# Odd layer of a two-layer trunk: inverse steps placed between projection tiles, keys first, norms folded into scalars

## The diff under test

Tiles of keys come first, then queries, values and the gate z. The input norm's factor per token is no longer applied to the input: the projection starts on x times the norm's gain, and VectorE multiplies each projected tile by the factor. The gate matmuls read x itself with weights that hold the gain. Keys and queries are no longer multiplied by their norms: the key norm goes into columns of scalars (kcol, vcol, ncol), the query norm into the output norm's epsilon. The decay matrix is one difference per chunk, with absolute value and exponential, and masks are multiplied on GpSimd. The inverse's steps are issued between projection tiles on all engines, single steps in tiles 13 to 23 and two per tile from 24 on. The intermediate y takes two buffers in place of five and lies in the space of the second output weight, which is loaded after the inverse. The third feed-forward block, too, starts from the residual tile by tile.

```diff
-OD_TILES = [t for a in (24, 8, 10, 26, 12, 14, 28, 0, 2, 4, 6, 16, 18, 20, 22, 30) for t in (a, a + 1)]
+OD_TILES = [t for a in (8, 10, 12, 14, 0, 2, 4, 6, 16, 18, 20, 22, 24, 26, 28, 30) for t in (a, a + 1)]
+N_CONV = 24
...
# SyncE
+            sp.wait_ge(o["u_pe"], 5 * NCH)
             load_dn(DN_OD + 1)
...
# TensorE
             def odd():
-                for l in range(16):
-                    project_in(GU_OD + l, 2 * l, h_lo_odd, None)
...
-                key_products(range(1, NCH))
-                first_inverse()
-                value_rows(range(4))
-                for level in range(5):
-                    double_inverse(level)
-                value_rows((4,))
+                gates()
+                for t in range(N_OD):
+                    project_odd(t)
+                    if t == 0:
+                        norm(NORM_OD)
...
+                    if 9 <= t < 14:
+                        key_products(t - 9)
+                    if 12 <= t < 17:
+                        first_inverse(t - 12)
+                    if t == 13:
+                        inverse_y(0)
+                    if 14 <= t < N_CONV:
+                        inverse_y(t - 13)
+                        inverse_tu(t - 14)
+                    if t in (17, 18):
+                        head_sums_odd(t - 15)
+                    if 19 <= t < N_CONV:
+                        query_products(t - 19)
...
+                    if t >= N_CONV:
+                        for m in (10 + 2 * (t - N_CONV), 11 + 2 * (t - N_CONV)):
+                            if m < 24:
+                                inverse_y(m + 1)
+                            if m < 25:
+                                inverse_tu(m)
...
-                    for part, h in ((0, h_hi), (1, h_lo_odd)):
-                        ins = mm(bank(4, T)[0:40, :], wab[:, k, :], h[:, k, :].bitcast(F32),
+                    pe.wait_ge(x_upd, X_OD - KT + k + 3)
+                    ins = mm(bank(4, T)[0:40, :], wab[:, k, :], xT[:, k, :], start=(k == 0), stop=(k == KT - 1))
...
-            def key_rstd(g):
...
-                    ins = mm(PS[:, 2048 + u * P:2048 + (u + 1) * P], hcol[:, g, u:u + 1].to_broadcast([P, P]),
-                             ident[:, :], start=True, stop=True)
...
# ScalarE
+                for t in range(N_OD):
+                    if t + 2 < N_OD:
+                        split_mix(GU_OD + t // 2 + 1, t + 2, (0,))
+                    if 1 <= t <= N_CONV:
+                        silu_tanh(t - 1)
+                    if t + 2 < N_OD:
+                        split_mix(GU_OD + t // 2 + 1, t + 2, (1,))
...
+                    if t < N_CONV:
+                        halo_tap(t)
...
+                    if 13 <= t < N_CONV:
+                        y_out(t - 13)
...
# VectorE
-                def unit_heads(g_):
...
-                    stt(c_, c_, scale, PS[:, 2048:2048 + 4 * T], ALU.mult, ALU.mult).then_inc(o["kq_ready"], 1)
...
+                def scale(t):
+                    ve.wait_ge((gu_half, gu_done)[t % 2], GU_OD + t // 2 + 1)
+                    raw = padded(odd_bank(t))[:, :, HALO:]
+                    by_token = rstd.rearrange("p (c t) -> p c t", t=CH)
+                    if t < N_CONV:
+                        tt(raw, raw, by_token, ALU.mult).then_inc(o["scaled"], 1)
...
+                for t in range(N_OD):
+                    scale(t)
+                    if 1 <= t <= N_CONV:
+                        silu(t - 1)
+                    if t < N_CONV:
+                        conv(t)
...
+                    if 14 <= t < N_CONV:
+                        update(t - 14)
...
+                    if t >= N_CONV:
+                        for m in (10 + 2 * (t - N_CONV), 11 + 2 * (t - N_CONV)):
+                            if m < 25:
+                                update(m)
...
-            norm(NORM_OD, C_MIX + 8, h32_odd, h_lo_odd)
             odd()
```

More of the change, by code:

```diff
@@ L265, in build @@
         dm_at = n
+        wab = view(RB, n, KT, 40)
         Dm = view(RB, n, NCH, C_PAIRS, P); n += 2560
@@ L638, in odd_bank_free, with project_odd @@
             def odd_bank_free(t):
-                if OD_TILES[t] < 24:
-                    return o["silu"], CONV_AT.index(t) + 1
-                return o["z_evac"], sum(tile_ >= 24 for tile_ in OD_TILES[:t + 1])
+                if t < N_CONV + 2:
+                    return o["silu"], t - 3
+                return o["z_evac"], t - N_CONV - 1
+            def project_odd(t):
+                n, j = GU_OD + t // 2, t % 2
+                if t == 0:
+                    pe.wait_ge(o["odd_open"], 1)
+                if t >= 4:
+                    pe.wait_ge(*odd_bank_free(t))
+                out = padded(odd_bank(t))[:, :, HALO:]
+                for k in range(KT):
+                    if k % 4 == 0:
+                        pe.wait_ge(mix_lo, mix_halves(n) + 2 * j + k // 4 + 1)
+                    if t == 0:
+                        pe.wait_ge(h_ready, KT * NORM_OD + k + 1)
+                    w_hi, w_lo = (w_mix[:, j, part, k * P:(k + 1) * P] for part in range(2))
+                    mm(out, w_hi, h_hi[:, k, :], start=(k == 0), stop=False)
+                    mm(out, w_hi, h_lo[:, k, :], start=False, stop=False)
+                    ins = mm(out, w_lo, h_hi[:, k, :], start=False, stop=(k == KT - 1))
+                    if k == 3:
+                        ins.then_inc(mix_half, 1)
+                ins.then_inc((gu_half, gu_done)[j], 1)
             def project_in(n, t, h_lo_, evac):
                 for j in range(2):
-                    if n < GU_OD and t + j >= 4:
+                    if t + j >= 4:
                         pe.wait_ge(evac, t + j - 3)
[L649 to L652, removed]
                     for k in range(KT):
@@ L957, in odd @@
+                    if t == 31:
+                        value_rows(3)
+                        value_rows(4)
                 recurrence()
@@ L989, in gate_rows, with head_sums_odd @@
                 ins.then_inc(o["row_pe"], 1)
[L991 to L1002, removed]
-            def key_rstd(g):
-                pe.wait_ge(o["rstd"], g + 1)
+            def head_sums_odd(g):
                 if g == 0:
@@ new lines, in head_sums_odd, with key_products @@
+                ins.then_inc(o["sum"], 1)
+            def key_products(c):
+                if c == 0:
+                    pe.wait_ge(o["silu"], 8)
+                else:
+                    pe.wait_ge(o["kk_used"], c)
+                    pe.wait_ge(o["kt_evac"], c)
+                for p in range(C_PAIRS):
+                    mm(bank(5)[:, p * P:(p + 1) * P], kv[:, p, c, :], kv[:, p, c, :], start=True, stop=True)
+                    ins = tr(bank(6)[:, p * P:(p + 1) * P], kv[:, p, c, :], ident[:, :])
+                ins.then_inc(o["kk_pe"], 1)
@@ new lines, in query_products, with first_inverse @@
+            def query_products(c):
+                if c == 0:
+                    pe.wait_ge(o["recip"], 4)
+                    pe.wait_ge(o["silu"], 16)
+                else:
+                    pe.wait_ge(o["kk_used"], NCH + c)
+                for p in range(C_PAIRS):
+                    ins = mm(bank(5)[:, p * P:(p + 1) * P], kv[:, p, c, :], qv[:, p, c, :], start=True, stop=True)
+                ins.then_inc(o["kk_pe"], 1)
+            def first_inverse(c):
+                pe.wait_ge(o["t1"], c + 1)
+                if c == 0:
+                    pe.wait_ge(o["recip"], 2)
+                else:
+                    pe.wait_ge(o["u1_evac"], c)
+                if c == 2:
+                    pe.wait_ge(o["kk_used"], NCH)
+                for p in range(C_PAIRS):
+                    ins = tr(bank(7 if c < 2 else 5)[:, p * P:(p + 1) * P], tT[:, c, p, :], ident[:, :])
+                ins.then_inc(o["u1_pe"], 1)
@@ new lines, in inverse_y @@
+            def inverse_y(m):
+                c = m % NCH
+                pe.wait_ge(o["bm"], m + 1)
+                if m:
+                    pe.wait_ge(o["y_evac"], m)
+                if m < NCH:
+                    pe.wait_ge(o["u1_evac"], c + 1)
+                else:
+                    pe.wait_ge(o["u_upd"], m - NCH + 1)
+                for p in range(C_PAIRS):
+                    ins = mm(bank(4)[:, p * P:(p + 1) * P], Dm[:, c, p, :], uT[:, c, p, :], start=True, stop=True)
+                ins.then_inc(o["y_pe"], 1)
@@ new lines, in inverse_tu @@
+            def inverse_tu(m):
+                c = m % NCH
+                pe.wait_ge(o["y_evac"], m + 1)
+                if m >= NCH:
+                    pe.wait_ge(o["t_upd"], m - NCH + 1)
+                if m < 4 * NCH:
+                    if m:
+                        pe.wait_ge(o["t_upd"], m)
+                    else:
+                        pe.wait_ge(o["kt_evac"], NCH)
+                    for p in range(C_PAIRS):
+                        ins = mm(bank(6)[:, p * P:(p + 1) * P], yT[:, m % 2, p, :], tT[:, c, p, :], start=True, stop=True)
+                    ins.then_inc(o["t_pe"], 1)
```

(240 more changed lines are left out.)

422 lines of the change are left out of this document (132 added, 290 removed).

## The program it belongs to

```python
h = _rmsnorm(x, prm['mix_norm'][i])
qkv, z, a, b = _split(h @ w_in, ODD_SIZES)
conv = xpad[:, 0:L] * conv_w[0]                 # xpad: conv_prev, then qkv
for j in range(1, CONV_WIDTH):
    conv = conv + xpad[:, j:j + L] * conv_w[j]
q, k, v = _split(jax.nn.silu(conv), (C_W, C_W, C_W))
q = _l2norm(q) * (C_HEAD_DIM ** -0.5)
k = _l2norm(k)
beta = jax.nn.sigmoid(b)
g = -jnp.exp(a_log) * jax.nn.softplus(a + dt_bias)
# for each chunk and head, with gcum the running sum of g:
kb = kc * bc[..., None]
lower = jnp.where(strict, (kb @ kc.T) * decay, 0.0)
sol = triangular_solve(eye + lower, [vc * beta, kb * exp(gcum)])   # u, w
v_new = u - w @ S
o = (qc * exp(gcum)) @ S + where(incl, (qc @ kc.T) * decay, 0) @ v_new
S = exp(g_last) * S + (kc * exp(g_last - gcum)).T @ v_new
...
o = _rmsnorm(o, norm_g) * jax.nn.silu(z)
x = x + o @ w_out
```

## The kernel as it stood

| | us |
|---|---|
| median of 3 runs | 1633.87 (1630.65 to 1635.8) |
| profiled execution, its own time | 1638.51 |
| its span in the profile | 1636.7 |
| TensorE matmuls busy | 1504.5 (92% of the span) |
| VectorE busy | 879.2 (54%) |
| ScalarE busy | 611.4 (37%) |
| GpSimd busy | 335.7 (21%) |

### Profiler output for the unedited kernel

One profiled execution on the slowest core, in us unless ns is written; L12 is line 12 of the kernel. 1 busy time (PEld: TensorE's weight loads), 2 busy tenths in 40 slices (PEclk: granted clock), 3 DMA queues, 4 the chain that ended last, 5 costly groups with the idle time before them and its releaser, 6 DMA issues.

```text
span 1636.7 us, 25810 instructions
## 1 busy us (share of the span) xinstructions
PE 1504.5 (92%) x10040; PEld 1462.2 (89%) x10040; DVE 879.2 (54%) x1427; ACT 611.4 (37%) x931; POOL 335.7 (21%) x328
## 2 busy tenths in 40 slices
PE   5999998997879999999999996799969888999997
PEld 5999997996769999999999995789958778999997
DVE  4666553377546666556666543535454344666642
ACT  5333324455334333324333223456411333433321
POOL 3000034653015000021000123445244024000000
PEclk9999999998889999999999998889979888999999
DMA  6556931435012656743557522323400021455661
GB/s 167 161 147 167 256 106 52 132 106 157 7 52 66 167 150 169 194 116 107 151 154 211 155 71 56 103 78 104 129 1 1 1 78 28 129 154 154 172 160 34
DMA packets 323309, 188.24 MB, mean 115 GB/s; under 512 B 10899, under 2 KB 320655, under 8 KB 323239
## 3 DMA queue, kind: packets, MB, share of 16 engines
q1 hardware_dynamic: 321088, 181.95, 40.3%
q0 software_dynamic: 1568, 5.29, 1.1%
q10 hardware_dynamic: 588, 0.12, 0.1%
HBM read 183.22 MB, written 4.11 MB: 114 GB/s over the span
## 4 chain that ended last, share of the span: by engine, by line
PE 87%; DVE 6%; ACT 5%; issue 1%; DMA 0%; POOL 0%; ACTq 0%; SPq 0%; DVEq 0%; POOLq 0%
PE PS L575 19%; PE PS L576 19%; PE PS L577 19%; PE PS L663 4%; PE PS L664 4%; PE PS L665 4%; PE PS L1077 1%; PE PS L1060 1%; PE PS L1072 1%; PE PS L633 1%; PE PS L635 1%; PE PS L634 1%; PE PS L1013 1%; PE PS L1150 1%; ACT RA L1211 1%
## 5 line engine op out<-in xcount | busy, mean ns | idle before, releaser
L575 PE MATMUL PS<-h_hi,w_parts 128*128 128x320 f32 x1408 | 439.0, 312 | 10.2 <-DVE h_lo L1725 10.1
L577 PE MATMUL PS<-h_hi,w_parts 128*128 128x320 f32 x1408 | 436.7, 310 | 0.0
L576 PE MATMUL PS<-h_lo,w_parts 128*128 128x320 f32 x1408 | 436.6, 310 | 0.0
L575 PEld LDWEIGHTS PS<-h_hi,w_parts 128*128 128x128 f32 x1408 | 265.9, 189 | 12.6 <-issue 10.5
L576 PEld LDWEIGHTS PS<-h_lo,w_parts 128*128 128x128 f32 x1408 | 265.9, 189 | 0.4 <-issue 0.2
L577 PEld LDWEIGHTS PS<-h_hi,w_parts 128*128 128x128 f32 x1408 | 265.7, 189 | 0.0
L1211 ACT ACTIVATE w_parts<-gu 128x1024 fp32r<-128x1024 f32 x176 | 176.7, 1051 | 159.8 <-PE PS L577 159.8
L1683 DVE TENSOR_TENSOR w_parts<-gu,w_parts 128x1024 fp32r<-128x1024 f32 x176 | 208.8, 1227 | 18.0 <-ACT w_parts L1211 17.9
L575 PE MATMUL PS<-act_hi,w_parts 128*128 128x320 f32 x704 | 217.5, 309 | 0.0
L576 PE MATMUL PS<-act_lo,w_parts 128*128 128x320 f32 x704 | 217.5, 309 | 0.0
L577 PE MATMUL PS<-act_hi,w_parts 128*128 128x320 f32 x704 | 217.5, 309 | 0.0
(11 more groups left out here) (362 smaller groups left out, 2159.8 us busy)
## 6 DMA issues: line engine op xcount, KB each, us to landing
gu<-in_ffn_w_gate SPq DMA_DIRECT2D x88, 512.0 KB, 3.9
gu<-in_ffn_w_up SPq DMA_DIRECT2D x88, 512.0 KB, 5.1
dn<-in_ffn_w_down SPq DMA_DIRECT2D x32, 1408.0 KB, 7.1
gu<-in_od_w_in SPq DMA_DIRECT2D x32, 512.0 KB, 4.9
gu<-in_ev_w_in SPq DMA_DIRECT2D x26, 512.0 KB, 4.7
dn<-in_ev_w_out SPq DMA_DIRECT2D x4, 1024.0 KB, 5.4
dn<-in_od_w_out SPq DMA_DIRECT2D x4, 1024.0 KB, 5.9
RB<-bias_rows POOLq DMA_DIRECT2D x2, 576.0 KB, 7.8
```

The costliest lines, as they stand in the source:

```text
L575: mm(out, w_hi, hi, start=first, stop=False)
L576: mm(out, w_hi, lo, start=False, stop=False)
L577: return mm(out, w_lo, hi, start=False, stop=last)
```

## On the chip

Run time went down by 3.9%.

The changed kernel took 1569.97 us (median of 4 runs, 1566.67 to 1573.88) against 1634.84 us before: a ratio of 0.9605, with a 95% interval of 0.9581 to 0.963, or 65 us (4%) less.

The account below looks back on a forecast made before the run. TensorE was taken to bound the odd layer's stage: 112 + 78 + 46 = 236 us of work, plus 3 opening, 15 stalls and 4 low clock, gives 258 us, 40 less than before. Forecast 1594 us, range 1576 to 1616.

Parts of the forecast that it names:

- TensorE bounds the stage, and its holes are what the change fills: Odd layer before the recurrence, 298 us: TensorE sets the time; inverse work fills its waits, such as 8 of 20 us busy.
- The doubling costs 70 groups of four matmuls at 1.11 us, 78 us: Doubling inverse in the odd layer: its 70 matmul groups remain on TensorE, at 1.11 us each, 78 us.
- Products, transposes, gates and sums, 46 us: Odd layer: the other work that must remain on TensorE, estimated at 46 us.
- 15 us of stalls, 3 at the opening, 4 at low clock: Odd layer: time added to 236 us of TensorE work; the 15 us fall in early tiles, which carry no inverse.
- 112: Odd layer's projection: 32 tiles of 24 matmuls that must remain on TensorE, 112 us.
- The chain of scaling, tap and convolutions: Early projection tiles: scaling, halo copy, three convolution steps and tanh take 4.5 to 5 us against 3.5 us of matmuls.
- The opening hole is emptied by projecting before the norm: Odd layer's opening, TensorE busy 26 of 40 us: projection ahead of the norm empties most of the hole, leaving 3 us.
- The recurrence and the output projection stay: Behind the odd layer's projection and inverse stage: the change leaves these two as they were.
- Evacuations and updates queue up and each tile takes 9.8 us: Rival: inverse work queues behind convolution steps on ScalarE and VectorE; stage 314 us, time 1650 us; chance of slower 0.04.
- the sum was 258 us for the stage: Odd layer after the change: 236 us of TensorE work + 3 opening + 15 stalls + 4 low clock.
- the 40 us of the forecast: Odd layer: the predicted gain, from 298 us to 258 us.

## Review

### Why the forecast had the direction and missed the size

**The main cause of the measured gain: the inverse's work no longer stands by itself behind the projection.** With the changed kernel's products, first steps and doubling taken out of the tiles again, 31 of its 65 us were given back (ratio 0.9796 against 0.9605). Within this, what the change was named after is the smaller half. Moving the doubling alone behind the projection gave back 12 us; moving the products, first transposes and query work behind the convolution tiles gave back 19 more. The doubling was dense by itself (2.96 us a step where three groups of matmuls are 2.67). The products were not: each chunk there passed from TensorE to VectorE and back, TensorE was busy for 24 of 40 us, and its granted clock fell to 0.61.

**The rest.** In the kernel before, leaving out most of the key and query norms gave 9 us, and opening the stage without waiting for the input norm gave 9 us. These four make 49 of 65 us. The other 16 us weren't tried by themselves; in the trace they go with half of the gate matmuls (8.75 to 4.43 us), with two waits behind VectorE's work on the gate rows (8.7 us together) that are gone, and with two at the opening of the third feed-forward block (2.7 us together) that are gone. Parts tried in two different kernels need not add up: the old opening, put back into the changed kernel, cost nothing.

**Point by point.**

- *TensorE bounds the stage, and its holes are what the change fills*: right. Idle TensorE in the stage fell from 49.9 to 14.8 us. The forecast took the inverse's work as a whole; of its parts the doubling filled less (12 us) than the products, first transposes and query work (19 us).
- *The doubling costs 70 groups of four matmuls at 1.11 us, 78 us*: this is the step that failed, a term of the sum put too high. 1.11 us was read from one T group. In the chain of the kernel before, the y group ahead of it and the U group behind it took 0.89 us:

```profile
1215.72 0.89 PE PS L1060 x8
1216.61 1.11 PE PS L1072 x8
1217.72 0.89 PE PS L1077 x8
```

- The T group must wait for VectorE's update of the T before it, which ended only at 1216.45 us; the group's first weight load starts at 1216.56. That the extra 0.22 us is the filling of TensorE's pipeline is argued from this, not tried. After the change, 62 of the 69 doubling groups on the chain took 0.89 us and seven took 1.11 to 1.13, so the doubling is 64 us, 14 less than forecast. The kernel before spent only 72 us on the whole doubling (1209.2 to 1281.5), so 78 us could not have been right. With the U groups issued twice, the stage grew by 0.87 us a group.
- The Trainium skill's page "TensorE: Matmul & The Clock Gate" (section "Single matmul latency") says that a single bf16 matmul at the full clock takes a fixed 166 ns beyond its columns. The trace agrees in kind, with float32 and a somewhat larger number: 1.11 - 0.89 = 0.22 us for the T group.
- The Trainium skill's page "FP8 and Floating Point Precision" (section "TensorE Precision Notes") counts 4 passes for a true float32 product. The trace agrees in the price: 0.89 us over 4 matmuls is 222 ns for 128 columns, or 56 ns a pass, where 128 columns at 2.4 GHz are 53.
- *Products, transposes, gates and sums, 46 us*: about 34 us by the chain after, at full clock (10 groups of products at 0.89, 15 of transposes at 0.44, gates 4.4, gate rows 4.7, sums 8.5, and about 1). This term was too high as well, by 12 us. The forecast names no rows for its 46 us, so why it was too high stays open.
- *15 us of stalls, 3 at the opening, 4 at low clock*: 22 us were allowed, and about 28 remain (238.5 less 112 + 64 + 34), 14.8 of them idle and most of the rest low clock (an estimate: a mean granted clock of 0.95 over 238.5 us loses 12 us). The size of the idle time was near, which is luck, as its place was not. The chain of scaling, tap and convolutions, put at 4.5 to 5 us a tile without a row for the whole, took 3.43 us, less than a tile's matmuls (3.5 us). The convolution steps' starts, from the chain of waits after:

```profile
1008.62 0.47 DVE RA L2113
...
1012.05 0.47 DVE RA L2113
...
1015.48 0.47 DVE RA L2113
...
1018.91 0.47 DVE RA L2113
```

- The stalls lay elsewhere: 5.4 us for the weights of an early tile, behind the norm's root and the gates on ScalarE, and a stretch around tiles 12 to 15 in which GpSimd, an engine the forecast did not name, is on the chain without a pause (TensorE stood still for 3.6 us of the 40 us from 1060 to 1100). Each tile there has two weight splits and three masks:

```profile
1059.37 1.29 POOL RB L2457
1060.65 1.26 POOL RA L2457
1061.91 1.24 POOL RB L2457
1063.15 2.96 POOL w_mix L2391 x2
1066.11 1.27 POOL RB L2457
1067.38 1.23 POOL RA L2457
1068.61 1.24 POOL RB L2457
1069.85 2.97 POOL w_mix L2391 x2
```

- *The opening hole is emptied by projecting before the norm*: the hole went, but not for that reason alone. With the old order put back into the changed kernel, the time was the same (ratio 0.9596 against 0.9605), as 3.6 us at the opening took the place of 3.1 us of waiting for weights.
- *The recurrence and the output projection stay*: no run shows otherwise. The stretch behind the stage took 349.7 us after and 353.2 before, but with the spreading issued twice the kernel before, too, took 348.9 there, and the changed kernel with its doubling behind the projection took 352.3.
- *Evacuations and updates queue up and each tile takes 9.8 us*: did not happen. Tiles with one doubling step and a query product took 7.1 us, 3.5 + 4 x 0.89, all TensorE.

So the sum was 258 us for the stage and it took 238.5: 14 less for the doubling's groups, 12 less for the other matmuls, 6 to 7 more for stalls and clock. The rest of the way from the 40 us of the forecast to 65 us is small: the forecast's stage starts 2 us later (985 against 983), and some 3 us of the gain lie outside the stage.

### What to carry to other kernels

Price moved TensorE work by groups that follow other matmuls, not by one that has just waited, and hold the sum against what the same work took as a block. Work that is dense by itself gains little between other tiles; work that goes back and forth between two engines in short steps gained most here (19 us against 12), as in its holes the granted clock was low, too. When work is spread between tiles, count every engine's queue for each tile: the stall may move to one that had time before.

### What the runs showed of the hardware that was not expected

The same VectorE subtraction of 128x512 from SBUF to SBUF took 684 ns while GpSimd was idle and 1.75 us while GpSimd multiplied without a pause. The view of one source line gives shortest, median and longest ns. In the changed kernel, with GpSimd busy for 20 of 20 us from 1060 on:

```profile
L2189 DVE TENSOR_TENSOR RA<-ident,RA x5: 1560/1753/1777, 1061.9 to 1087.5; 128x512 f32<-128x512 f32 x5
```

In the kernel before, where GpSimd's masks ended during the first of the five:

```profile
L2127 DVE TENSOR_TENSOR RA<-ident,RA x5: 691/691/1633, 1195.9 to 1202.2; 128x512 f32<-128x512 f32 x5
```

With the products behind tile 23, where GpSimd had ended:

```profile
L2177 DVE TENSOR_TENSOR RA<-ident,RA x5: 684/684/685, 1130.2 to 1132.6; 128x512 f32<-128x512 f32 x5
```

The Trainium skill's page "GPSIMD Engine Reference" (section "1. Specifications") says that GpSimd shares its SBUF interfaces with VectorE, with contention for instructions with two SBUF inputs; this instruction has two. The trace agrees, at 2.5 times the time. The update with one input in PSUM kept its 680 ns in both kernels.

The same group of matmuls can cost nearly twice as much at another granted clock: ten spreading matmuls took 2.23 us at 1.00, and 3.80 and 4.13 us at 0.58 and 0.59. Issued twice, the third and the fourth group ran at 1.00 and took 4.57 and 4.73 us for twenty. What raised the clock there is not shown.
